# The stretch between the two layers as one pipeline over 128-token tiles: combine, LayerNorm, keys, values, queries and a 16-of-64 rotation

### What is the reference?

```python
for layer in range(DEPTH):                       # 2 layers, D = 2048
    if layer < N_A:
        mix = conformer_conv(h, ...)
    else:
        q = rope_partial((h @ w_q[bi] + b_q[bi]).reshape(B, L, N_HEADS, HEAD_DIM), pos)   # 32 heads of 64
        att = swa_with_sinks(q, k_sh, v_sh, sinks[bi])
        mix = att.reshape(B, L, N_HEADS * HEAD_DIM) @ w_o[bi] + b_o[bi]
    h = layer_norm(ALPHA * h + mix, ln_mix_g[layer], ln_mix_b[layer])
    ffn = hier_moe(h, ...)                       # 32 experts, 2 of them for each token
    h = layer_norm(ALPHA * h + ffn, ln_ffn_g[layer], ln_ffn_b[layer])
    if layer == N_A - 1:
        k_sh = rope_partial((h @ w_k + b_k).reshape(B, L, N_KV_HEADS, HEAD_DIM), pos)     # 4 heads of 64
        v_sh = (h @ w_v + b_v).reshape(B, L, N_KV_HEADS, HEAD_DIM)

def rope_partial(x, pos):                        # half = 8: only the first 16 of 64 are rotated
    x1 = x[..., :half]
    x2 = x[..., half:ROT_DIM]
    return jnp.concatenate([x1 * cos - x2 * sin, x2 * cos + x1 * sin, x[..., ROT_DIM:]], axis=-1)
```

### What was edited?

Combine, LayerNorm, transposition, keys and values (one 512-wide block) and queries (four 512-wide blocks) run tile by tile, with the tokens of the tile as the stationary operand and the weights streaming. All of the weights for it are loaded ahead (`wkv`, `wqr`), the biases come in by a matmul with ones against a split bias, `bias_split` of 2560 columns, which is made in the first step of the convolution. The normalisation of the next tile is laid between the blocks of this one. The rotation runs on the 16 rotated dimensions alone, with tokens on partitions, and the rotated rows are transposed back by TensorE into `KT` and `QT`. A conversion is issued for each of the eight tiles that have queries, and reads `hbq`, the cast rows of the next tile; the rest of the 24 stay for the attention.

```diff
@@ -331,13 +332,13 @@
             S.copy(POOL, wsl[k][:, 0:width], src(i), f'wsl{k}', writes=[wslB[k]])
         return load
 
-    def bias_split(i, off, scr):
-
-        bsp, Bb = M.put(f"bsp{i}", [128, D], off, BF16)
-        b, Bf = M.put(f"bsrc{i}", [128, D], scr)
-        t, Bt = M.put(f"btmp{i}", [128, D], scr + 8192)
-        p, Bp = M.put(f"bpart{i}", [128, D], scr + 16384, BF16)
-        S.copy(SP, b[:], bias_d[i], 'bias', writes=[Bf])
+    def bias_split(i, off, scr, src, w):
+
+        bsp, Bb = M.put(f"bsp{i}", [128, w], off, BF16)
+        b, Bf = M.put(f"bsrc{i}", [128, w], scr)
+        t, Bt = M.put(f"btmp{i}", [128, w], scr + 4 * w)
+        p, Bp = M.put(f"bpart{i}", [128, w], scr + 8 * w, BF16)
+        S.copy(SP, b[:], src, 'bias', writes=[Bf])
         for r in range(3):
             S.op(DVE, lambda e: e.tensor_copy(out=p[:], in_=b[:]), reads=[Bf], writes=[Bp])
...
@@ -906,7 +905,10 @@
         loadw(j + 1)
         if j >= 2:
             convert(0, 2)
+        if j == 0:
+            bsq, B_bsq = bias_split(2, BSQ0, P0 + 38400, biasq_d[:, :], 2560)
...
-    combine(0, TILES0, to_cols)
...
-    def rope_evac(P, Bp, n, c0, c1, bias_ap, dst_ap, dstB):
-        raw, Braw = fscr.get()
-        S.op(ACT, lambda e: e.activation(out=raw[:, 0:n], in_=P[:, 0:n], func=AF.Identity, bias=bias_ap), reads=[Bp, B_cf], writes=[Braw])
-        P2, Bp2 = pr2.get()
-        S.op(PE, lambda e: e.matmul(P2[:, 0:n], lhsT=pswap, rhs=raw[:, 0:n], start=True, stop=True), reads=[Braw, B_cf], writes=[Bp2])
-        t1, Bt1 = fscr.get()
-        S.op(DVE, lambda e: e.tensor_tensor(out=t1[:, 0:n], in0=raw[:, 0:n], in1=cs[:, 0, c0:c1], op=ALU.mult), reads=[Braw, B_cs], writes=[Bt1])
-        t2, Bt2 = fscr.get()
-        S.op(DVE, lambda e: e.tensor_tensor(out=t2[:, 0:n], in0=P2[:, 0:n], in1=cs[:, 1, c0:c1], op=ALU.mult), reads=[Bp2, B_cs], writes=[Bt2])
...
-    for j in range(NJ):
-        loadq(j + 1)
-        convert(1, 1)
-        k_ = 1 - j % 2
-        w = wsl[k_][:, 0:2048].rearrange("p (k m) -> p k m", k=NJ)
-        for tg in (G1, G2):
-            c0, c1 = tg
-            n = c1 - c0
-            P, Bp = pr.get()
-            S.group(PE, [lambda e, kc=kc: e.matmul(P[:, 0:n], lhsT=w[:, kc, :], rhs=hbcol(kc, c0, c1), start=(kc == 0), stop=(kc == NJ - 1)) for kc in range(NJ)],
-                    reads=[wslB[k_], HB[tg]], writes=[Bp])
-            rope_evac(P, Bp, n, c0, c1, cfv('bq', j), QT[:, j, c0 - TE:c1 - TE], B_QT[tg])
...
+    wkv, B_wkv = M.put("wkv", [128, NJ, 512], P0, BF16)
+    S.copy(POOL, wkv[:].rearrange("p k m -> p (k m)"), wkv_d[:, :], 'wkv', writes=[B_wkv])
+    wqr = []
+    for q in range(4):
+        wqr.append(M.put(f"wqr{q}", [128, 4, D], P0 + 16384 * (q + 1), BF16))
+        S.copy(POOL, wqr[q][0][:].rearrange("p k m -> p (k m)"), wq_d[:, q * 4 * D:(q + 1) * 4 * D], f'wq{q}', writes=[wqr[q][1]])
+    qo = P0 + 81920
+    chb = Rot([M.put(f"cq_h{i}", [128, D], qo + i * 8192) for i in range(2)])
+    cya, B_cya = M.put("cq_ya", [128, D], qo + 16384)
+    cyb, B_cyb = M.put("cq_yb", [128, D], qo + 24576)
+    gq = load_gb('ffn0', qo + 32768)
+    qo = XS2 + 2560
+    assert P0 + 81920 + 49152 <= qo
     QT, _q = M.put("QT", [128, NJ, TO], qo, BF16, 2)
     B_QT = {G1: _q[0], G2: _q[1]}
     qo += NJ * TO * 2
-    cs, B_cs = M.put("cs_sb", [128, 2, T], qo)
-    qo += 2 * T * 4
     KT, B_KT = M.put("KT", [128, 2, T], qo, BF16)
     qo += 4 * T
     V, B_V = M.put("V", [128, 10, 260], qo, BF16)
     qo += 5216
     aoff = qo
-    fscr = Rot([])
-    for i in range(5):
-        fscr.items.append(M.put(f"fq{i}", [128, 512], qo))
-        qo += 2048
-    S.copy(SP, cs[:].rearrange("p a t -> p (a t)"), cs_d[:, :], 'cs', writes=[B_cs])
-    pr = prot([0, 1, 2, 3])
-    pr2 = prot([4, 5])
-    pswap = cfv('pswap')
-
-    def rope_evac(P, Bp, n, c0, c1, bias_ap, dst_ap, dstB):
-        raw, Braw = fscr.get()
-        S.op(ACT, lambda e: e.activation(out=raw[:, 0:n], in_=P[:, 0:n], func=AF.Identity, bias=bias_ap), reads=[Bp, B_cf], writes=[Braw])
-        P2, Bp2 = pr2.get()
-        S.op(PE, lambda e: e.matmul(P2[:, 0:n], lhsT=pswap, rhs=raw[:, 0:n], start=True, stop=True), reads=[Braw, B_cf], writes=[Bp2])
-        t1, Bt1 = fscr.get()
-        S.op(DVE, lambda e: e.tensor_tensor(out=t1[:, 0:n], in0=raw[:, 0:n], in1=cs[:, 0, c0:c1], op=ALU.mult), reads=[Braw, B_cs], writes=[Bt1])
-        t2, Bt2 = fscr.get()
-        S.op(DVE, lambda e: e.tensor_tensor(out=t2[:, 0:n], in0=P2[:, 0:n], in1=cs[:, 1, c0:c1], op=ALU.mult), reads=[Bp2, B_cs], writes=[Bt2])
-        S.op(DVE, lambda e: e.tensor_tensor(out=dst_ap, in0=t1[:, 0:n], in1=t2[:, 0:n], op=ALU.add), reads=[Bt1, Bt2], accw=[dstB])
-
-    for gp in range(2):
-        w = wsl[gp % 2][:, 0:2048].rearrange("p (k m) -> p k m", k=NJ)
-        for (c0, c1) in [(0, 16), (48, 176), G1, G2]:
-            n = c1 - c0
-            P, Bp = pr.get()
-            S.group(PE, [lambda e, kc=kc: e.matmul(P[:, 0:n], lhsT=w[:, kc, :], rhs=hbcol(kc, c0, c1), start=(kc == 0), stop=(kc == NJ - 1)) for kc in range(NJ)],
-                    reads=[wslB[gp % 2], HB[tg_of(c0)]], writes=[Bp])
-            rope_evac(P, Bp, n, c0, c1, cfv('bk', gp), KT[:, gp, c0:c1], B_KT)
-    S.copy(POOL, wsl[0][:, 0:4096], wv_d[:, :], 'wsl0', writes=[wslB[0]])
-    wv = wsl[0][:, 0:4096].rearrange("p (k m) -> p k m", k=NJ)
-
-    hm, B_hm = M.put("hm", [128, NJ, 128], XS, BF16)
-    S.op(DVE, lambda e: e.memset(hm[:].rearrange("p k t -> p (k t)"), 0.0), writes=[B_hm])
-    for i in range(4):
-        S.op(DVE, lambda e: e.tensor_copy(out=hm[:, :, 32 * i:32 * i + 16], in_=hbE[:, :, 0:16]), reads=[HB[G0]], writes=[B_hm])
+    hbq, B_hbq = M.put("hbq", [128, D], qo, BF16)
+    hTq = Rot([M.put(f"hTq{i}", [128, NJ, 128], qo + 4096 + i * 4096, BF16) for i in range(2)])
+    qrow, B_qrow = M.put("qrow", [128, 36, 64], qo + 12288, BF16)
+    rot, B_rot = M.put("rot", [128, 36, 2, 8], qo + 16896)
+    rc, B_rc = M.put("rotc", [128, 36, 2, 8], qo + 19200)
+    rsn, B_rsn = M.put("rots", [128, 36, 2, 8], qo + 21504)
+    assert qo + 23808 <= BSQ0
     V4 = V[:].rearrange("p v (h x) -> p v h x", x=65)
     S.op(DVE, lambda e: e.memset(V4[:, :, :, 64:65], 1.0), writes=[B_V])
-    for vi, c0 in enumerate([0] + [48 + 128 * m for m in range(9)]):
-        P, Bp = pr.get()
-
-        def vlhs(kc):
-            return hm[:, kc, :] if vi == 0 else hbcol(kc, c0, c0 + 128)
-        S.group(PE, [lambda e, kc=kc: e.matmul(P[:, 0:256], lhsT=vlhs(kc), rhs=wv[:, kc, :], start=(kc == 0), stop=(kc == NJ - 1)) for kc in range(NJ)],
-                reads=[wslB[0], HB[tg_of(c0)], B_hm], writes=[Bp])
-        S.op(DVE, lambda e: e.tensor_tensor(out=V4[:, vi, :, 0:64], in0=P[:, 0:256].rearrange("p (h x) -> p h x", h=4),
-                                            in1=cfv('bvb').rearrange("p (h x) -> p h x", h=4), op=ALU.add), reads=[Bp, B_cf], accw=[B_V])
-    loadq = stream([wsl[1], wsl[0]], [wslB[1], wslB[0]], lambda j: wq_d[j], 2048, NJ)
-    loadq(0)
-    for j in range(NJ):
-        loadq(j + 1)
-        convert(1, 1)
-        k_ = 1 - j % 2
-        w = wsl[k_][:, 0:2048].rearrange("p (k m) -> p k m", k=NJ)
-        for tg in (G1, G2):
-            c0, c1 = tg
-            n = c1 - c0
-            P, Bp = pr.get()
-            S.group(PE, [lambda e, kc=kc: e.matmul(P[:, 0:n], lhsT=w[:, kc, :], rhs=hbcol(kc, c0, c1), start=(kc == 0), stop=(kc == NJ - 1)) for kc in range(NJ)],
-                    reads=[wslB[k_], HB[tg]], writes=[Bp])
-            rope_evac(P, Bp, n, c0, c1, cfv('bq', j), QT[:, j, c0 - TE:c1 - TE], B_QT[tg])
-
-
-    bsp, B_bsp = bias_split(1, BSP0, P0 + 38400)
+    cq = {}
+    hr0, B_hr0 = hres[0]
+    y0, B_y0 = ysc[0]
+
+    def qload(i):
+        if i < len(TILES0):
+            n = TILES0[i][1]
+            a = row0(0, i)
+            cq[i] = chb.get()
+            S.copy(SP, cq[i][0][0:n, :], hr0[a:a + n, :], f'ch{i % 2}', reads=[B_hr0], writes=[cq[i][1]])
+            S.copy(SP, cya[0:n, :], y0[a:a + n, :], 'ca0', reads=[B_y0], writes=[B_cya])
+            S.copy(SP, cyb[0:n, :], y0[ROWS[0] + a:ROWS[0] + a + n, :], 'cb0', reads=[B_y0], writes=[B_cyb])
+
+    def qnorm(i):
+
+        if i >= len(TILES0):
+            return [lambda: None] * 5
+        n = TILES0[i][1]
+        r, Br = cq[i]
+        (st, Bst), (mv, Bmv), (sd, Bsd), (rs, Brs) = lnw.get()
+        g, b = gq
+
+        def sum_a():
+            S.op(DVE, lambda e: e.scalar_tensor_tensor(out=r[0:n, :], in0=r[0:n, :], scalar=ALPHA, in1=cya[0:n, :], op0=ALU.mult, op1=ALU.add), reads=[B_cya], writes=[Br])
+
+        def sum_b():
+            S.op(DVE, lambda e: e.tensor_tensor(out=r[0:n, :], in0=r[0:n, :], in1=cyb[0:n, :], op=ALU.add), reads=[B_cyb], writes=[Br])
+            qload(i + 1)
+
+        def stats():
+            for q in range(4):
+                S.op(DVE, lambda e: e.bn_stats(out=st[0:n, q, :], in_=r[0:n, q * 512:(q + 1) * 512]),
+                     reads=[Br], writes=[Bst] if q == 0 else [], accw=[] if q == 0 else [Bst])
```

(191 more changed lines are left out.)

### Where does the old version spend its time?

One profiled execution on the slowest core, in us unless ns is written; L12 is line 12 of the kernel. 1 busy time (PEld: TensorE's weight loads), 2 busy tenths in 40 slices (PEclk: granted clock), 3 DMA queues, 4 the chain that ended last, 5 costly groups with the idle time before them and its releaser, 6 DMA issues.

```text
span 3184.6 us, 41335 instructions; the slowest of 8 cores (3107.9 to 3184.6 us)
## 1 busy us (share of the span) xinstructions
PE 1957.3 (61%) x15956; PEld 1252.3 (39%) x16159; DVE 1083.5 (34%) x1502; ACT 638.0 (20%) x927; POOL 467.7 (15%) x581
## 2 busy tenths in 40 slices
PE   4979999749944333676711777436893534566630
PEld 3545555315533333555511432113452423455530
DVE  3112121375452111222268333425445111222258
ACT  1000101342211111222223111235121111222210
POOL 0000000000014111343300000000001312333400
PEclk9989999879977666889965899655996767789875
DMA  6699677714376998788867299690527899988877
GB/s 113 92 142 124 89 109 95 98 43 152 119 147 134 225 213 192 193 187 191 217 228 282 64 124 130 111 142 15 193 102 160 171 206 225 186 193 196 198 229 277
DMA packets 101392, 502.27 MB, mean 158 GB/s; under 512 B 40320, under 2 KB 40960, under 8 KB 51424
## 3 DMA queue, kind: packets, MB, share of 16 engines
q0 software_dynamic: 78688, 310.86, 56.7%
q1 hardware_dynamic: 22512, 188.76, 16.6%
HBM read 904.27 MB, written 205.47 MB: 348 GB/s over the span
## 4 chain that ended last, share of the span: by engine, by line
PE 48%; another core or an unknown queue 16%; DMA 12%; DVE 9%; issue 8%; ACT 5%; POOL 0%; DVEq 0%; ACTq 0%; SPq 0%; POOLq 0%
PE ps L751 9%; PE ps L900 8%; PE ps L445 7%; PE ps L761 5%; PE ps L922 4%; PE ps L919 4%; DMA wex<-w 3%; PE ps L1079 3%; PE ps L417 2%; DMA wslq<-wq 2%; DMA tbl<-g_rec,g_row 2%; DMA c_yb<-ysc 1%; DMA xs<-xe 1%; DVE lnst L367 1%
## 5 line engine op out<-in xcount | busy, mean ns | idle before, releaser
L751 PE MATMUL ps<-xT,wex 128*128 128x128 bf16 x6208 | 410.5, 233 | 281.5 <-DMA wex<-w 256.1
L751 PEld LDWEIGHTS ps<-xT,wex 128*128 128x128 bf16 x6208 | 402.1, 106 | 317.4 <-issue 306.0
L761 PE MATMUL ps<-wex,hid 128*128 128x512 bf16 x679 | 201.3, 446 | 200.9 <-DVE xT L736 88.8
L769 DVE TENSOR_SCALAR y<-ps,g_tabs 128x512 f32<-128x512 f32 x194 | 139.0, 748 | 468.6 <-ACT y L767 369.4
L900 PE MATMUL ps<-yb,diag 128*128 128x512 bf16 (+1 forms) x1457 | 260.7, 333 | 4.2 <-DVE yb L935 2.5
L767 ACT ACTIVATE y<-ps,g_tabs 128x512 f32<-128x512 f32 x194 | 133.4, 688 | 436.0 <-DMA ysc<-y,g_idst 353.0
L756 DVE TENSOR_TENSOR hid<-ps,sa 128x256 bf16<-128x256 f32 x97 | 41.2, 425 | 440.8 <-ACT sa L754 399.2
L731 PE MATMUL ps<-cb_sb,xg 128*128 128x128 bf16 x1552 | 109.9, 222 | 130.5 <-DMA xg<-hrow,g_itok 120.3
L761 PEld LDWEIGHTS ps<-wex,hid 128*128 128x128 bf16 x776 | 77.2, 108 | 284.8 <-issue 234.4
L900 PEld LDWEIGHTS ps<-yb,diag 128*128 128x128 bf16 x1488 | 134.4, 97 | 124.5 <-issue 6.0
L157 POOL DMA_DIRECT2D wex<-w x135 | 75.1, 574 | 711.3 <-PE ps L445 359.6
(11 more groups left out here) (198 smaller groups left out, 2540.6 us busy)
## 6 DMA issues: line engine op xcount, KB each, us to landing
wex<-w POOLq DMA_DIRECT2D x135, 1024.0 KB
wbf<-w POOLq DMA_DIRECT2D x57, 1024.0 KB, 21.1
wex<-wbf SPq DMA_DIRECT2D x19, 3072.0 KB
hres<-rt SPq DMA_DIRECT2D x17, 1024.0 KB, 3.9
c_h<-hres SPq DMA_DIRECT2D x17, 1024.0 KB, 6.1
c_ya<-ysc SPq DMA_DIRECT2D x17, 1024.0 KB, 8.6
c_yb<-ysc SPq DMA_DIRECT2D x17, 1024.0 KB, 10.6
wsl<-win POOLq DMA_DIRECT2D x16, 1024.0 KB, 12.3
```

The lines of the kernel that those rows point to most:

```text
L751: S.group(PE, [lambda e, kc=kc: e.matmul(PH[:, c:c + 128], lhsT=w13[:, kc, c:c + 128], rhs=xt[:, kc, :], start=(kc == 0), stop=(kc == NJ - ...
L761: S.group(PE, [lambda e, f=f: e.matmul(P[:, :], lhsT=hd[:, f, :], rhs=w2[:, f, q * 512:(q + 1) * 512], start=(f == 0), stop=(f == 1)) for ...
L769: S.op(DVE, lambda e: e.tensor_scalar(out=dst, in0=P[:, :], scalar1=gate, scalar2=None, op0=ALU.mult), **kw)
```

### How fast was the old version?

| what | value |
|---|---|
| time, median of 3 runs | 3191.32 us (3173.14 to 3255.72) |
| profiled execution, its own time | 3185.94 us |
| its span, slowest of 8 cores | 3184.6 us (fastest core 3107.9) |
| granted TensorE clock of that core | 0.810 |
| busy: PE, DVE, ACT, POOL | 1957.3, 1083.5, 638.0, 467.7 us |
| DMA moved | 502.27 MB, mean 158 GB/s |

### What happened to the run time?

New time over old: 0.9715, so faster.

The kernel took 3089.1 us (median of 4 runs, 3086.65 to 3093.97) against 3184.13 us for the kernel before (median of 4, 3173.14 to 3255.72); the ratio is 0.9715, 95% interval 0.9674 to 0.9755. The run of 3255.72 us fell in a slower state and, like such runs in the experiments, is left out of the ratio; the other three have a median of 3176.94 us, 88 above the changed kernel. The prediction was 3103 us, range 3055 to 3145.

The account below looks back on a forecast made before the run. The prediction took VectorE and DMA to bound the old combine and DMA the old queries, with TensorE, VectorE's chain and DMA close together in each new tile. Its sum was 3191 - 100 + 12 = 3103 us, range 3055 to 3145.

Parts of the forecast that it names:

- Three stretches one after the other, limited by different engines, become one: Last expert scatter to last query matmul, 405 us: combine, keys/values and queries overlap, 25 to 26 us per tile.
- About 100 us saved in the stretch: Last expert scatter to last query matmul: eight tiles take 200 us, ending near 1915 instead of about 2013.
- The first query block waits for the weight stream, the row loads of three tiles add to it, and the two tiles ahead of the queries hide behind it: Start of the stretch: 10 MB of weights take 81 us, rows add about 30; first query block near 1715.
- Eight conversions move to the attention, whose DMA has idle time: Query stretch: its 16 expert-weight conversions are halved, the other eight go to the attention; its 56.57 us stall stays.
- The new bias split holds VectorE 20 us, of which 12 were charged: Before the first GLU: a 2560-wide bias split holds VectorE 20 us and adds 12 us to the kernel.
- The way to the other side: the clock falls to 0.50 in the pipeline, 3233 us: Query tiles: at granted clock 0.50 a tile takes 41 us, eight take 328, and the kernel 3233 us.

### Why was the prediction right?

The main cause of the measured gain is the overlap of the next tile's normalisation with this tile's matmuls. With that overlap alone undone, and all else of the change kept, the stretch from the last expert matmul to the first score matmul grew from 312.5 to 432.9 us, above the 413.7 us of the kernel before, and the kernel was 1.3% slower than it (0.5 to 2.1%). That rise holds two things: the normalisation behind the matmuls, and a granted clock of 0.77 where the pipeline has 0.98, with TensorE waiting in every tile.

- *Three stretches one after the other, limited by different engines, become one.* Right. In the kernel before, VectorE and DMA had TensorE idle through the combine, and DMA at 95% limited the queries. In the changed kernel a 25 us window holds 22 us of TensorE and 16.5 us of VectorE. TensorE, 20.7 busy us of 23.7, is the main limit of a tile; the rest is the cast of the next tile and the way through evacuation and rotation, as the prediction had it.
- *About 100 us saved in the stretch.* Measured 101.2, but two terms were off in opposite ways. The first query matmul was put 107 us after the last scatter and came 122 us after it (124.4 after the last expert matmul); the eight tiles were put at 25 to 26 us, 200 in all, and took 182, with 23.7 us for a tile in the steady part. That the sum came out so close is luck: 15 us too little and 18 too much.
- *The first query block waits for the weight stream, the row loads of three tiles add to it, and the two tiles ahead of the queries hide behind it.* The mechanism was half right. The weights landed some 77 us after their issue (81 were reckoned), but the first query matmul came 42 us later. The rows had shared the DMA engines with the stream (one load landed after 41 us, together with the last weights), and then two tiles were normalised one behind the other, 20 us each, in the open; from 1663 to 1720 us the DMA share was 0.63. With 6 of the 10 MB left out the start fell from 124.4 to 97.3 us, so these 6 MB cost 27 us of it; what the other 4 cost was not measured. The Trainium skill, page "DMA: Bandwidth & Descriptors", section "Queues, rings and completion order", says that a DMA engine takes turns between its queues packet by packet. The trace agrees, in that a row load issued at 1628.19 us landed at 1659.80, ahead of the last weights, issued at 1595.71 on another queue and landed at 1672.73; the next row load took 41.17 us.
- *Eight conversions move to the attention, whose DMA has idle time.* Right, and used up by it: first to last score matmul 207.2 us before, 200.5 after, within the spread of the cores, with the stall behind the output weights unchanged (56.57 us before, 55.85 after). But behind that stall the DMA share rose from 0.49 (2040 to 2158 us, kernel before) to 1.00 (1990 to 2113 us, changed kernel; core 7 in both), and five conversions of 17.4 to 18.6 us now stand on the chain there; whether a further one would still be free was not tried. What the eight were worth could be overrated: moving them in the kernel before shortened its stretch by only 17.5 us, since its TensorE queue, 5.65 us per block with the fp32 swap matmul and the wait for it, was right behind DMA as a limit (178 us of 192). In the pipeline they are worth more: a second conversion per tile added 38.9 us, which leaves 62 of the 101 us to the pipeline with as many conversions as before.
- *The new bias split holds VectorE 20 us, of which 12 were charged.* The 20 were right (18.7 busy us), the charge was mis-sized. The convolution lost 18 us on the mean, and had 666.5 us again with the split left out (685.5 with it). By the order of the program TensorE has the matmuls of two token groups ahead of the first GLU and then waits for VectorE, so nearly all of the passes reach the end; in the window from 60 to 90 us TensorE did 15.2 us of work instead of 30.0, and the granted clock was 0.74 instead of 1.00.
- *The way to the other side: the clock falls to 0.50 in the pipeline, 3233 us.* (Its terms, 328 us for 200, add up to 3231.) It did not: 0.93 in its first 50 us and 1.00 after. With the overlap undone it did fall part of the way, to 0.77 from 1750 to 1900 us.

The whole was -101 + 18 = -83 us, the measured fall of the mean span; -88 was predicted. The slowest core of the two traces fell by 95 us. In the trace before, one core stood 35 us behind the others after slow first experts, whose mean time is the same in both kernels (561.7 and 561.1 us); which core is last there differs from trace to trace and is no effect that any run here puts down to the change.

Still open: how much of the start a load of the first rows ahead of the weights would bring back was not tried. Nor was the rotation on 16 of 64 dimensions, or the weights as the streaming operand, tested alone; the runs show only that without the overlap they bring no gain.

### What carries over to other kernels?

Where a stretch that only VectorE and DMA work in is followed by one that TensorE works in, cut both into the same tiles and put the next tile's vector work between this tile's matmuls; here a tile fell from 41.2 us to 23.7, near the 20.7 that TensorE is busy, and the start, which the first tiles' loads and the weights share, still took 124 us. A one-time preparation on VectorE, issued ahead of the first work that feeds TensorE, cost nearly its full length here (18 of 18.7 us). Before moving background copies away from a stage that DMA limits, look for the limit right behind it: in the kernel before it was 14 us away.

### What did the runs show of the hardware?

- A load of 1 MB of rows landed in 41.17 us beside a stream of 10 MB of weights that are cast on the way, against a median of 8.3 us for the nine such loads of the stretch.
- An fp32 matmul of 128x128 by 128x512 took 1.10 us on the chain, as two records, at a granted clock of 1.00, where a bf16 one took 0.217 (3.47 for sixteen).
- In this kernel a tile's buffer that a background copy names as read is held until that copy has landed, and the chain then shows the copy (24.22 and 28.79 us) and not the engine that waits.
